# The last projection of a two-block layer stack with tokens stationary and weight rows moving, column spreads by transposes, and half blocks in the last round of a triangular inverse

### What is the reference?

```python
# first block, per head and chunk
lmat = where(strict, einsum('cd,md->cm', k_beta, k) * decay, 0)
tmat = triangular_solve(lmat, eye, lower=True, unit_diagonal=True)
# l2_normalize(q), l2_normalize(k); o = rms_norm(o, gdn_norm_w) * silu(z)

# second block, the end
merged = sigmoid(g_ssm) * (y_ssm @ w_branch_ssm) + sigmoid(g_att) * (y_att @ w_branch_att)
out = merged @ w_out                       # 512 x 1024 times 1024 x 1024
return x + rmsnorm(out, post_g)            # the norm is over the 1024 columns of one token
```

### Which lines change?

The last projection takes 128 tokens as the stationary side and moves 512 columns of a weight row slice. Its weights no longer pass the ring: all eight row slices (512 KB each) are loaded to a place of their own once the last user of that place is done, and are rounded and split during `wba` tiles 2 to 6. The sums of squares are taken per 128 tokens by ScalarE with an accumulating square, and the residual is transposed ahead of the last products of each half. Four spreads become transposes of the broadcast column. In the last round of the inverse only the 64 x 64 block that is not zero is multiplied, and its mask falls away.

```diff
+OUT_HOMES = ((2, "raw"), (3, "raw"), (3, "high"), (4, "raw"), (4, "high"), (5, "raw"), (5, "high"), (6, "high"))
+MASKS = LEVELS - 1
...
         tail = [tile("wba", mt, mov="b") for mt in range(KD)]
-        self.run(self.dense([t._replace(bank=n % 2) for n, t in enumerate(tail)]))
-        self.run(self.dense([tile("wout2", mt, mov="m", bank=mt % 2) for mt in range(KD)]))
-        self.add(("norm_sum", "post"))
+        q = self.dense([t._replace(bank=n % 2) for n, t in enumerate(tail)])
+        q[KD - 1].append(("post_rows",))
+        for k, (mt, _) in enumerate(OUT_HOMES):
+            q[(mt + 1) * KD - 1].append(("out_split", k))
+        self.run(q)
         for n in range(2 * NT):
-            self.add(("out", n))
+            for k in range(KD):
+                self.add(("out_mm", n, k))
+                if k == KD - 3:
+                    self.add(("out_turn", n))
+            self.add(("out_sq", n))
+            if n % 2:
+                self.add(("out_root", n // 2))
+            self.add(("out_scale", n))
+            if n % 2:
+                self.add(("out", n - 1), ("out", n))
...
# sync engine
-        for t in range(NT):
-            sp.wait_ge("out_ready", 2 * t + 2)
-            nc.sync.dma_start(out[0, cc(t), :], toks[:, t, :]).then_inc(ev("out_stored"), 16)
+        sp.wait_ge("tile_done", max(last_of(kind) for kind in ("qkv2", "za", "ga")))
+        for k in range(KD):
+            nc.sync.dma_start(out_raw[k][:], w_out_2[0][cc(k), :]).then_inc(ev(f"early_in{k}"), 16)
+        for n in range(2 * NT):
+            half = slice(n % 2 * T, (n % 2 + 1) * T)
+            sp.wait_ge("out_ready", n + 1)
+            nc.sync.dma_start(out[0, cc(n // 2), half], toks[:, n // 2, half]).then_inc(ev("out_stored"), 16)
...
# tensor engine: spread, step_g_spread and step_g_ospread alike
-                ins = mm(bank[b_][:, cc(t)], norm_col[:, o:o + 1].broadcast_to([P, P]), ident[:], start=True, stop=True)
+                ins = turn(bank[b_][:, cc(t)], norm_col[:, o:o + 1].broadcast_to([P, P]), ident[:])
...
# step_g_y
-                ins = mm(A[:, cc(t)], Ms(sl, s)[:, cc(t)], Xf[sl][:, cc(t)], start=True, stop=True)
+                if s < MASKS:
+                    ins = mm(A[:, cc(t)], Ms(sl, s)[:, cc(t)], Xf[sl][:, cc(t)], start=True, stop=True)
+                else:
+                    ins = mm(A[HALF:P, left(t)], LTt[sl][0:HALF, right(t)], Xf[sl][0:HALF, left(t)], start=True, stop=True)
...
# step_g_z
-                ins = mm(B[:, cc(t)], Yc[sl][:, cc(t)], XT[sl][:, cc(t)], start=True, stop=True)
+                if s < MASKS:
+                    ins = mm(B[:, cc(t)], Yc[sl][:, cc(t)], XT[sl][:, cc(t)], start=True, stop=True)
+                else:
+                    ins = mm(B[0:HALF, right(t)], Yc[sl][HALF:P, left(t)], XT[sl][HALF:P, right(t)], start=True, stop=True)
...
+        def step_out_mm(n, k):
+            t, h = n // 2, n % 2
+            o, cols = bank[n % 4][:], slice(h * T, (h + 1) * T)
...
+            pe.wait_ge("m_out", k + 1)
+            pe.wait_ge("w_split", len(split_no) + k + 1)
+            x_hi, x_lo = m_hi[:, k, cc(t)], m_lo[:, k, cc(t)]
+            mm(o, x_hi, out_hi[k][:, cols], start=k == 0, stop=False)
+            mm(o, x_hi, out_lo[k][:, cols], start=False, stop=False)
+            ins = mm(o, x_lo, out_hi[k][:, cols], start=False, stop=k == KD - 1)
...
# scalar engine
+        def step_out_split(k):
+            act.wait_ge(f"early_in{k}", out_landed[k])
+            act.wait_ge("tile_done", done(first["wba"] + OUT_HOMES[k][0]))
+            do(out_hi[k][:], out_raw[k][:], ACT.Copy).then_inc(ev("w_rounded"), 1)
+
+        def step_out_sq(n):
...
+            do(out_junk[n % 2][:], bank[n % 4][:], ACT.Square, scale=float(D) ** -0.5,
+               accum_out=out_sums[:, n:n + 1]).then_inc(ev("out_sq"), 1)
...
# vector engine
+        def step_out_split(k):
+            dve.wait_ge("w_rounded", len(split_no) + k + 1)
+            tt(out_lo[k][:], out_raw[k][:], out_hi[k][:].bitcast(F32), ALU.subtract).then_inc(ev("w_split"), 1)
+
+        def step_out_scale(n):
...
+            tt(out_scaled[n % 4][:], bank[n % 4][:], post_rows[:, n % 2 * T:(n % 2 + 1) * T], ALU.mult).then_inc(ev("out_scaled"), 1)
+
+        def step_out_root(t):
+            dve.wait_ge("out_sq", 2 * t + 2)
+            stt(norm_col[:, t:t + 1], out_sums[:, 2 * t:2 * t + 1], RMS_EPS, out_sums[:, 2 * t + 1:2 * t + 2], ALU.add,
+                ALU.add).then_inc(ev("out_mean"), 1)
+
         def step_out(n):
...
+            stt(toks[:, t, h * T:(h + 1) * T], out_scaled[n % 4][:], norm_col[:, NT + t:NT + t + 1], bank[4 + n % 4][:], ALU.mult,
+                ALU.add).then_inc(ev("out_ready"), 1)
...
# GpSimd
+        def step_out_root(t):
+            pool.wait_ge("out_mean", t + 1)
+            nc.gpsimd.tensor_tensor(norm_col[:, NT + t:NT + t + 1], norm_col[:, t:t + 1], half[:, 0:1], ALU.pow).then_inc(ev("out_rstd"), 1)
```

More of the change, by code:

```diff
@@ L36 @@
 Z2, XBC2, DT2, Q2, K2, V2, F2, ZA2, GS2, GA2 = 0, 1024, 3072, 3088, 4112, 5136, 6160, 6176, 7200, 8224
-BADA, CVEC, N1, N2, NF, PRE, POST, SSMG, CB, GN = 0, 48, 56, 64, 72, 80, 88, 96, 104, 120
+BADA, CVEC, N1, N2, NF, PRE, SSMG, CB, GN = 0, 48, 56, 64, 72, 80, 88, 96, 112
 CQKV, CSC, CX = 0, 48, 60
@@ L54 @@
            "prob_turned": ("z", HG * (LEVELS - 2)), "pv": ("ws", HG * (NT - 1)),
-           "dt_turned": ("ab_turned", 1), "resid_turned": ("kv", HG * (NT - 1)), "fin_turned": ("o", HG * NT)}
+           "dt_turned": ("ab_turned", 1), "resid_turned": ("kv", HG * (NT - 1))}
     ROWS = {"z2_silu": ("z_silu", HG), "gs_sig": ("sc_c", HG), "za_silu": ("qkv_silu", 3 * HG), "ga_sig": ("qk_sq", 2 * HG),
@@ L65 @@
             "hidden": ("xT_ready", KD), "ssm_part": ("sc_y", HG), "att_val": ("sc_u", HG), "m_val": ("sc_conv", HG),
-            "inv_sum": ("g_mean", HG), "neg_max": ("o_mean", HG), "fin_ready": ("cols", 3), "nf_mean": ("skip_rows", 1),
+            "inv_sum": ("g_mean", HG), "neg_max": ("o_mean", HG), "out_scaled": ("cols", 3), "nf_mean": ("skip_rows", 1),
             "out_ready": ("neg_rates", 1), "prob": ("rates", 2), "prob_kept": ("cact", 1), "v_kept": ("ab_beta", 1)}
-    INPUT = {"levels": ("consts", 10), "squared": ("x_sq", NT), "mean": ("x_mean", 1), "rstd_col": ("x_rstd", 1),
+    INPUT = {"levels": ("consts", 10), "squared": ("x_sq", NT), "mean": ("x_mean", 1), "rstd_col": ("x_rstd", 1), "out_mean": ("x_mean", 3), "out_rstd": ("x_rstd", 3),
              "scaled": ("x_scaled", NT), "sums": ("xr_turned", KD), "a_rounded": ("xr", KD)}
     LOADS = {"gate_back0": ("g_rows_in0", 64), "gate_back1": ("g_rows_in1", 64), "gate_back2": ("x_in", 64),
-             "gate_back3": ("vec_in", 16 * 19), "gate_stored": ("scratch_in", 64)}
+             "gate_back3": ("vec_in", 16 * 18), "gate_stored": ("scratch_in", 64)}
     FOLLOWS = {**LOADS, **GDN, **ROWS, **MIX, **ONCE, **INPUT}
@@ L131, in gdn_steps @@
     for s in range(1, LEVELS):
-        out += both("g_y", s) + [3] + (both("g_mask", s + 1) if s + 1 < LEVELS else []) + both("g_z", s) + [4]
+        out += both("g_y", s) + [3] + (both("g_mask", s + 1) if s + 1 < MASKS else []) + both("g_z", s) + [4]
     out += both("g_uw") + [3]
@@ L473, in program @@
     level_at = mem.at
-    level = [mem.take(f"level{s}", [P, P]) for s in range(LEVELS)]
+    level = [mem.take(f"level{s}", [P, P]) for s in range(MASKS)]
     col_a = mem.take("col_a", [P, P])
@@ L477, in program @@
     ada_row = mem.take("ada_row", [P, 2 * P])
-    work = mem.at
-    assert work % LINE == 0
+    work = mem.at = (mem.at + LINE - 1) // LINE * LINE
     mlp = Memory(nc, work, nc.sbuf_usable_end)
@@ L562, in program @@
     PT = [F(f"PT{j}") for j in range(4)]
+    post_at = tw.at - 3 * LINE
     sgm = [F(f"sgm{j}") for j in range(SG)]
@@ L569, in program @@
     mval = PT[0]
-    fin = nc.alloc_sbuf_tensor_at("fin", [P, KD, T], F32, offset=fin_at)
     toks = nc.alloc_sbuf_tensor_at("toks", [P, NT, D], F32, offset=gate_at)
     fw = Memory(nc, early_at, work)
-    fq = [fw.take(f"fin_sq{i}", [P, T]) for i in range(2)]
-    facc = fw.take("fin_acc", [P, T])
+    out_raw = [fw.take(f"out_raw{k}", [P, D]) for k in range(KD)]
+    out_lo = [nc.alloc_sbuf_tensor_at(f"out_lo{k}", [P, D], F32R, offset=early_at + 4 * D * k) for k in range(KD)]
+    out_scaled = [nc.alloc_sbuf_tensor_at(f"out_scaled{i}", [P, T], F32, offset=fin_at + LINE * i) for i in range(4)]
+    post_rows = nc.alloc_sbuf_tensor_at("post_rows", [P, D], F32, offset=post_at)
+    out_junk = [PT[3], Sx[3]]
+    out_sums = stat[:, 0, :]
     bank = [nc.alloc_psum_tensor(f"bank{i}", [P, T], F32) for i in range(8)]
@@ L598, in cc, with left, right @@
         return slice(t * P, (t + 1) * P)
+    HALF = P // 2
+    def left(t):
+        return slice(t * P, t * P + HALF)
+    def right(t):
+        return slice(t * P + HALF, (t + 1) * P)
     early = [nc.alloc_sbuf_tensor_at(f"early{i}", [P, D], F32, offset=(fin_at if i < 8 else early_at) + 4 * D * (i % 8))
@@ L626, in program @@
```

(119 more changed lines are left out.)

17 lines of the change are left out of this document (3 added, 14 removed).

### What did one profiled run look like?

The page is one execution under the profiler, slowest core; times in us unless marked ns, Lnnn a source line. Parts: engine busy times, 40 slices in busy tenths (PEclk is TensorE's granted clock), DMA queues, the critical chain, the costliest instruction groups (busy, mean ns, idle before and its releaser), DMA issues.

```text
span 1478.4 us, 18311 instructions
## 1 busy us (share of the span) xinstructions
PE 1406.2 (95%) x7495; PEld 1146.6 (78%) x7495; DVE 742.9 (50%) x1368; ACT 571.8 (39%) x866; POOL 74.3 (5%) x93
## 2 busy tenths in 40 slices
PE   5999998998999999999998989889899999999998
PEld 3678886887878888888886878778787777777787
DVE  3467544734543333333437674765554555555553
ACT  4452124122333222223334636355323555557331
POOL 3003101310000000000000000000000000000000
PEclk9999998999999999999999999999999999999999
DMA  9243234221613333333332423333234332332221
GB/s 357 75 129 100 86 100 128 83 63 56 227 59 100 100 99 89 98 93 102 94 92 77 123 72 112 99 89 100 57 100 129 86 94 78 86 86 76 85 82 57
DMA packets 222413, 148.49 MB, mean 100 GB/s; under 512 B 8029, under 2 KB 211026, under 8 KB 221818
## 3 DMA queue, kind: packets, MB, share of 16 engines
q1 hardware_dynamic: 217136, 133.48, 31.0%
q10 hardware_dynamic: 5194, 13.84, 2.6%
HBM read 143.55 MB, written 3.75 MB: 100 GB/s over the span
## 4 chain that ended last, share of the span: by engine, by line
PE 78%; DVE 10%; ACT 5%; DMA 3%; issue 2%; SPq 2%; POOL 0%; ACTq 0%; DVEq 0%
PE bank L811 21%; PE bank L813 21%; PE bank L812 21%; DVE w_lo L1613 2%; DMA s_csB<-row_scratch 2%; PE bank L1092 2%; PE bank L1112 1%; ACT w_hi L1187 1%; PE bank L972 1%; PE bank L958 1%; PE bank L1101 1%; PE bank L969 1%; SPq L750 1%; PE bank L849 1%; PE bank L1065 1%
## 5 line engine op out<-in xcount | busy, mean ns | idle before, releaser
L1613 DVE TENSOR_TENSOR w_lo<-raw,w_hi 128x1024 fp32r<-128x1024 f32 (+2 forms) x202 | 246.2, 1223 | 374.0 <-ACT w_hi L1187 372.8
L811 PE MATMUL bank<-a_hi,w_hi 128*128 128x512 f32 (+2 forms) x744 | 300.1, 403 | 6.0 <-DVE a_lo L1603 3.1
L812 PE MATMUL bank<-a_lo,w_hi 128*128 128x512 f32 (+2 forms) x744 | 293.1, 394 | 0.0
L813 PE MATMUL bank<-a_hi,w_lo 128*128 128x512 f32 (+2 forms) x744 | 292.8, 394 | 0.0
L811 PE MATMUL bank<-b_hi,w_hi 128*128 128x512 f32 x616 | 247.7, 402 | 8.9 <-DVE b_lo L1599 4.4
L1187 ACT ACTIVATE w_hi<-raw 128x1024 fp32r<-128x1024 f32 (+2 forms) x202 | 208.5, 1036 | 87.7 <-PE bank L813 73.3
L813 PE MATMUL bank<-b_hi,w_lo 128*128 128x512 f32 x616 | 240.9, 391 | 0.0
L812 PE MATMUL bank<-b_lo,w_hi 128*128 128x512 f32 x616 | 240.7, 391 | 0.0
L811 PEld LDWEIGHTS bank<-a_hi,w_hi 128*128 128x128 f32 (+2 forms) x744 | 140.4, 189 | 41.4 <-issue 11.1
L813 PEld LDWEIGHTS bank<-a_hi,w_lo 128*128 128x128 f32 (+2 forms) x744 | 140.3, 189 | 31.9 <-issue 0.3
L812 PEld LDWEIGHTS bank<-a_lo,w_hi 128*128 128x128 f32 (+2 forms) x744 | 140.7, 189 | 28.4
(11 more groups left out here) (356 smaller groups left out, 1731.1 us busy)
## 6 DMA issues: line engine op xcount, KB each, us to landing
raw<-in_w_in SPq DMA_DIRECT2D x100, 512.0 KB, 3.8
raw<-in_w_ada SPq DMA_DIRECT2D x24, 512.0 KB, 4.2
raw<-in_w_gate SPq DMA_DIRECT2D x22, 512.0 KB, 3.7
raw<-in_w_up SPq DMA_DIRECT2D x22, 512.0 KB, 3.7
early<-in_w_ada SPq DMA_DIRECT2D x16, 512.0 KB, 10.4
raw<-in_w_out SPq DMA_DIRECT2D x16, 512.0 KB, 4.0
raw<-in_w_down SPq DMA_DIRECT2D x16, 448.0 KB, 3.7
late<-in_w_ada SPq DMA_DIRECT2D x8, 512.0 KB, 8.5
```

The costliest lines, as they stand in the source:

```text
L811: mm(o, hi_k, x_hi, start=t.start and first_k, stop=False)
L812: mm(o, hi_k, x_lo, start=False, stop=False)
L813: last = mm(o, lo_k, x_hi, start=False, stop=t.stop and last_k)
L1613: tt(w_lo[s][:, 0:size], raw[s][:, 0:size], w_hi[q][:, 0:size].bitcast(F32), ALU.subtract).then_inc(ev("w_split"), 1)
```

### How long did it take before?

| | before |
|---|---|
| time, median of 3 (lowest to highest), us | 1483.27 (1482.21 to 1485.12) |
| profiled execution, its own time, us | 1479.62 |
| its span, us | 1478.4 |
| mean granted TensorE clock | 0.98 |
| TensorE busy, matmuls (share of the span), us | 1406.2 (95%) |
| VectorE busy, us | 742.9 (50%) |
| ScalarE busy, us | 571.8 (39%) |
| GpSimd busy, us | 74.3 (5%) |
| share of TensorE in the chain that ended last | 78% |

### What did the forecast say?

TensorE, busy for 95% of the span, was taken to bound nearly all of the kernel, with a serial chain of other engines setting the end. Savings of 5.7, 6.6 and 3.0 us summed to 15.3 us: 1468 us, range 1463.5 to 1474.

### Did it help?

New time over old: 0.9912, so faster.

The changed kernel takes 1470.69 us in the median (1467.12 to 1474.83, 4 executions) where the kernel before took 1484.19 us: a ratio of 0.9912, 95% interval 0.9888 to 0.9937. That is 13.5 us less, and inside the range that was given. In a second set of executions it took 1473.23 us beside 1484.16 us, ratio 0.9926 (0.9901 to 0.9952). The profiled execution of it has a span of 1465.9 us, 12.5 us less than that of before.

A forecast was written before the change was run, and what follows sets the result against it.

The forecast's parts named there:

- The projection: End of the kernel: only the last 128 tokens remain after the last product, saving 5.7 us.
- The stretch from the last square to the end: End of the span: 12.6 us before, 6.9 us after, with power 1.01, two VectorE steps 1.34 and store 3.3.
- The projection's own TensorE time: Last projection: keeps 192 products of the same size, so its TensorE time should not change.
- late weights: Start of last projection: 4 MB of weights land late, TensorE waits over 20 us, about 1490 us; slower by over 0.2%: 0.03.
- The spreads: 76 float32 products in norms and GDN outputs become transposes at half cost: 8.4 us less, 6.6 us after state-space losses.
- the 1.8 us of its own 16 spreads: State-space stage: TensorE idles 18.1 us until VectorE is done, so these spreads' 1.8 us are probably lost.
- The half blocks: Last round of the inverse: 32 products, 7.1 us, get half the columns; 3.0 us of 3.6 taken as saved.

### Why was the prediction right on the time, and where its terms were off?

The total was right: 1468 us in a range of 1463.5 to 1474 was forecast, 1470.69 us measured, and 1473.23 in a second set. That it came out so well is in part luck: the projection and the half blocks, each timed alone, gave 1.0 and 2.5 us more than their terms, which makes up for about half of the 6.6 us forecast for the spreads, a gain that the medians hardly show. The main cause of the outcome is the last projection with tokens at rest: with that part alone the kernel took 1476.4 us instead of 1483.15, so it gives 6.7 us; the half blocks alone took 1477.63 us, 5.5 us less. Both together, without the transposed spreads, took 1472.33 us beside 1484.16, 11.8 us less, and adding the spreads did not make it faster (1473.23 us).

- **The projection (5.7 us forecast).** The mechanism was right: only 128 tokens are left to norm, scale and store behind the last product. The stretch from the last square to the end is 5.1 us instead of 12.6. The forecast had 6.9 for it, because it took the power over four columns (1.01 us) where one column takes 0.54, and a store of 3.3 us where the last of two half-size stores takes 2.2; with one store of full size it is 2.75 us. Less the 0.4 us of residual transposes that moved ahead of the square, the trace gives 7.1 us and the timing 6.7.
- **The projection's own TensorE time (no change forecast).** Right: its 192 products are busy for 75.8 us after and 75.5 us before, and TensorE waits for no weight slice at its start. The forecast named late weights as the strongest way to a slower kernel. They take 8.7 us to land, as the line of the changed kernel's DMA issues below shows (size, us to landing), and that is early enough.

```profile
out_raw<-in_w_out SPq DMA_DIRECT2D x8, 512.0 KB, 8.7
```

- **The spreads (6.6 us forecast): this step failed.** That a float32 product is two records of 0.11 us and a transpose one was right; 76 spreads free 8.6 us of TensorE. Wrong was that this comes off the time everywhere but in the state-space stage. Part of it was lost ahead of that stage: TensorE, ahead of the others now, waits 1.2 us instead of 0.2 for the VectorE step ahead of the inverse, 6.2 instead of 5.3 for a row of the modulation, 3.6 instead of 3.2 for the last head's low part and 4.9 instead of 4.4 for the first low parts of the state-space projection, 2.8 us together. In one pair of traces the granted clock was lower as well: over two stretches it was 0.84 and 0.77 with the spreads, 0.95 and 1.00 without, and there matmuls ran at half clock (1.2 GHz, one after 0.43 us) where without the spreads they ran at 2.4 GHz (0.23 us). But the kernel with the new projection alone, whose spreads are products, fell to half clock in the second of these stretches too, behind the same wait of 2.8 us, so the transposes are not shown to be the reason. Alone the spreads gave 1.4 us, and inside the whole change nothing that the medians show. Whether the state-space stage swallows the 1.8 us of its own 16 spreads, as forecast, stays open: from the wait ahead of its first group to the first wait behind its last group the kernel with the spreads gained 0.4 us on the one without them in one trace and 2.5 in another.
- **The half blocks (3.0 us forecast).** TensorE's part is 2.1 us: sixteen records take 1.07 us instead of 1.78, less what is lost at the edges of a group, and in the trace the second pair of heads is 1.0 us shorter. The timing has 5.5 us, with a granted clock of 0.982 in the median against 0.979, and 3.9 us at equal clock by the line below. The forecast lies between the trace and the timing; why the clock was higher there isn't settled.

How much is clock can be estimated. A common straight line through all 82 timed executions (time against mean granted clock, one slope and one level for each kernel) gives 0.85 us for each thousandth of clock. At a clock of 0.980, by this line:

| kernel | executions | us at 0.980 | less than before |
|---|---|---|---|
| before | 35 | 1482.4 | |
| projection alone | 12 | 1476.0 | 6.4 |
| spreads alone | 12 | 1478.1 | 4.4 |
| half blocks alone | 7 | 1478.6 | 3.9 |
| changed, without spreads | 6 | 1472.1 | 10.4 |
| changed | 10 | 1469.7 | 12.7 |

At equal clock the spreads are worth 2.3 us inside the change (give or take 1.3) and 4.4 us alone, so a quarter to a half of what they freed, and the lower clock takes most of that. The scatter about the line is 1.2 us, and the line takes it that clock costs all kernels alike. The kernels' own lines don't agree on that: 1.0 us for each thousandth before and 0.5 with the spreads alone, and the half blocks' own seven executions (1477.2 to 1478.5 us from 0.979 to 0.983) hardly show a slope.

In TensorE: Matmul & The Clock Gate, section "Part 4: PE-mode transpose", the Trainium skill says that a transpose doesn't count as a busy TensorE in the way a matmul does. The traces here don't settle whether that lowers the clock in this kernel. From 100 to 200 us, where the first pair's spreads lie, it is 1.00 in the changed kernel with and without the transposes. In the kernel before with nothing but the transposes it is 0.95 there, but the matmuls at half clock (99 to 109 us) lie ahead of the first of these spreads at 110.8, and the kernel with the new projection alone, with products, has such a stretch as well (97 to 107 us).

### What carries over to other kernels?

A norm that needs all columns of a token is best fed by a projection that finishes tokens one group after another: what stands behind the last product is then one group's work, here 5.1 us instead of 12.6. Time that is taken off a busy engine inside a long stage can be given back in part at the next points where it waits for another engine, here 2.8 of 8.6 us: look for those points ahead, and read whether the wait there grows. Compare executions of TensorE-bound kernels at the same granted clock, since here one thousandth of it went with 0.85 us, and a part worth 2 us can disappear in it.

### What did the runs show that was not expected?

- The profiled execution of before (1479.62 us) was faster than 33 of 35 timed ones beside the experiments (1479.06 to 1489.9 us), and these follow the clock: 1479.1 to 1481.7 us at 0.981 and 0.982, 1488.7 to 1489.9 at 0.973. The difference of two single profiles was 12.5 us here, close to the medians, but a part of 2 us can't be read from it.
- Records of 64 x 64 blocks with 64 columns took 0.067 us each on the chain against 0.111 for full blocks, so half the columns saved 40% and not 50%. Another 0.18 us were lost per group at its edges, since the time from the matmul ahead of a group to the one behind it fell by 0.53 us where the group itself fell by 0.71.
- A power on GpSimd took 0.54 us for 128 x 1 and 1.01 us for 128 x 4.
